# Adding up the squares of the residual chunks on POOL instead of VectorE in the three stages ahead of the seven-product FFNs

**Trace summary.** One profiled execution on the slowest core, in us unless ns is written; L12 is line 12 of the kernel. 1 busy time (PEld: TensorE's weight loads), 2 busy tenths in 40 slices (PEclk: granted clock), 3 DMA queues, 4 the chain that ended last, 5 costly groups with the idle time before them and its releaser, 6 DMA issues.

```text
span 2803.4 us, 40913 instructions
## 1 busy us (share of the span) xinstructions
PE 2754.4 (98%) x15824; PEld 2347.0 (84%) x15824; DVE 1604.3 (57%) x2870; ACT 1394.2 (50%) x2468; POOL 1136.5 (41%) x637
## 2 busy tenths in 40 slices
PE   9999999999999998999999998999999999899999
PEld 7888888777778887999888877999887777899887
DVE  5333354655554368777444549777437667877633
ACT  4332234555655545656335656556335565655523
POOL 4444442322235334554432224554444334455543
PEclk9999999999999999999999999999999999999999
DMA  4443242222223222333321112333322342233322
GB/s 162 157 137 127 93 155 71 77 84 79 79 83 121 83 76 87 110 105 107 100 80 55 61 44 89 106 106 113 100 86 90 110 131 91 87 106 106 115 85 83
DMA packets 92905, 276.01 MB, mean 98 GB/s; under 512 B 15239, under 2 KB 21639, under 8 KB 92072
## 3 DMA queue, kind: packets, MB, share of 16 engines
q1 hardware_dynamic: 82796, 257.10, 27.8%
q0 software_dynamic: 9440, 15.16, 1.6%
q10 hardware_dynamic: 476, 1.12, 0.1%
HBM read 271.13 MB, written 10.58 MB: 100 GB/s over the span
## 4 chain that ended last, share of the span: by engine, by line
PE 89%; DVE 8%; ACT 2%; issue 1%; DMA 0%; SPq 0%; DVEq 0%; ACTq 0%
PE bank L609 10%; PE bank L610 10%; PE bank L611 10%; PE bank L680 8%; PE bank L935 7%; PE bank L681 7%; PE bank L682 7%; PE bank L939 7%; PE bank L937 7%; PE bank L1231 1%; PE bank L962 1%; PE bank L1003 1%; PE bank L989 1%; DVE h_lo L2429 1%; DVE t_full L2441 1%
## 5 line engine op out<-in xcount | busy, mean ns | idle before, releaser
L3206 POOL TENSOR_TENSOR w_lo<-raw,w_hi 128x1024 fp32r<-128x1024 f32 (+1 forms) x290 | 754.4, 2606 | 1203.1 <-ACT w_hi L1524 1203.1
L1524 ACT ACTIVATE w_hi<-raw 128x1024 fp32r<-128x1024 f32 (+1 forms) x292 | 328.4, 1129 | 681.5 <-PE bank L611 525.5
L3219 POOL TENSOR_TENSOR lo_s<-raw_s,hi_s 128x512 fp32r<-128x512 f32 x198 | 260.6, 1316 | 296.8 <-ACT hi_s L1580 234.1
L935 PE MATMUL bank<-a_hi,w_hi 128*128 128x512 f32 x808 | 323.2, 400 | 3.1 <-DVE a_lo L2553 2.4
L939 PE MATMUL bank<-a_lo,w_hi 128*128 128x512 f32 x808 | 318.8, 394 | 0.0
L937 PE MATMUL bank<-a_hi,w_lo 128*128 128x512 f32 x808 | 317.1, 392 | 0.0
L609 PE MATMUL bank<-h_hi,w_hi 128*128 128x512 f32 x704 | 274.2, 390 | 1.6 <-DVE h_lo L2429 1.6
L610 PE MATMUL bank<-h_hi,w_lo 128*128 128x512 f32 x704 | 273.9, 389 | 0.0
L611 PE MATMUL bank<-h_lo,w_hi 128*128 128x512 f32 x704 | 273.9, 389 | 0.0
L680 PE MATMUL bank<-b_hi,hi_s 128*128 128x256 f32 x792 | 226.8, 286 | 16.6 <-issue 8.9
L609 PE MATMUL bank<-a_hi,w_hi 128*128 128x512 f32 x600 | 234.4, 391 | 0.0
(11 more groups left out here) (428 smaller groups left out, 6301.0 us busy)
## 6 DMA issues: line engine op xcount, KB each, us to landing
raw<-in_w SPq DMA_DIRECT2D x228, 512.0 KB, 3.3
raw<-in_w SPq DMA_DIRECT2D x64, 704.0 KB, 4.0
u_raw<-in_ws SPq DMA_DIRECT2D x66, 512.0 KB, 3.7
raw_s<-in_ws SPq DMA_DIRECT2D x132, 256.0 KB, 3.2
bias_rows<-bias_table POOLq DMA_DIRECT2D x4, 2048.0 KB, 30.2
strip<-bias_rows SPq DMA_DIRECT2D x16, 448.0 KB, 4.1
cw<-in_cw POOLq DMA_DIRECT2D x4, 1024.0 KB, 6.3
terms<-forget_cumsum SPq DMA_DIRECT2D x8, 512.0 KB, 8.4
```

The costliest lines, as they stand in the source:

```text
L935: mm(dst, high[:, w], hi[:, b], start=b == 0, stop=False)
L1524: act(w_hi[HI[v]][:, 0:nk * P], raw[LO[v]][:, 0:nk * P], ACT.Copy).then_inc(sem("w_hi_ready"), 1)
L3206: eng.tensor_tensor(w_lo[LO[v]][:, 0:nk * P], raw[LO[v]][:, 0:nk * P], w_hi[HI[v]][:, 0:nk * P].bitcast(F32), ALU.subtract).then_inc(sem(" ...
L3219: eng.tensor_tensor(lo_s[i][:, :], src, hi_s[i][:, :].bitcast(F32), ALU.subtract).then_inc(sem(done), 1)
```

**Timings so far.**

| what | before |
|---|---|
| time, median of 3 runs (lowest to highest) | 2806.82 us (2806.61 to 2807.42) |
| the profiled execution | 2805.16 us, its span 2803.4 us |
| busy share of the span | PE 98%, DVE 57%, ACT 50%, POOL 41% |
| chain that ended last | PE 89%, DVE 8%, ACT 2%, issue 1% |
| granted TensorE clock, mean | 0.993 |
| the three stages, first `x` (L2435) | at 1054.78, 1679.67 and 2353.20 us |

**Reference program.**

```python
def rmsnorm(x, g):
    y = x * lax.rsqrt(jnp.mean(x * x, axis=-1, keepdims=True) + EPS)
    return y * g

x = x + (g_nsa * o_nsa + g_conv * o_conv + g_mem * o_mem) @ w_out      # update "wo0"
x = x + 0.5 * swiglu_ffn(rmsnorm(x, ffn2_norm_g), ffn2_w_in, ffn2_w_out)   # FFN 1
...
h = h + merge_heads(mix) @ sb_w_o[i]                                   # update "sb_o"
h = h + swiglu(rms_norm(h, ffn_norm_g[i]), ffn_w_gu[i], ffn_w_d[i])    # FFN 2
...
h = h + merge_heads(mix) @ fox_w_o[j]                                  # update "fox_o"
h = h + swiglu(rms_norm(h, ffn_norm_g[i]), ffn_w_gu[i], ffn_w_d[i])    # FFN 3
```

**Change tried.** The add of a chunk's square to `sqsum` leaves VectorE's loop over the chunks and goes to POOL's `pairs`. There it stands behind the unit whose `w_lo` POOL makes for the same chunk; the adds of chunks 5, 6 and 7 stand behind `a11(0)` and ahead of `a12(0)`. The five units that are worked off inside the loop are taken out of the `rests` call ahead of it. The memset of `sqsum` stays on VectorE, and `sqsum_done` is given by POOL.

```diff
--- before.py
+++ after.py
@@ -2456,13 +2456,6 @@
                         eng.scalar_tensor_tensor(out=b2_lo[:, j, :], in0=x[:, k, :], scalar=vcol(gain, k),
                                                  in1=b2_hi[:, j, :].bitcast(F32), op0=ALU.mult, op1=ALU.subtract)\
                             .then_inc(sem("lo_done"), 1)
-                    wait("x_squared", squares0[name] + k + 1)
-                    if k:
-                        wait("square_added", squares0[name] + k)
-                    eng.tensor_tensor(sqsum[:, :], sqsum[:, :], squares[k % 2][:, :], ALU.add).then_inc(sem("square_added"), 1)
-                    if k == NCH - 1:
-                        wait("square_added", squares0[name] + NCH)
-                        eng.sem_inc(sem("sqsum_done"), 1)
                     wait("hi_done", tb + 2 * k + 2)
                     if k < 4:
                         eng.tensor_tensor(t1_lo[:, k, :], t1_full[:, k, :], t1_hi[:, k, :].bitcast(F32), ALU.subtract)\
@@ -3211,6 +3204,14 @@
                 for v in range(a, min(b, NU)):
                     rest(v)
 
+            def add_square(f, k):
+
+                name = BEFORE[f]
+                eng.wait_ge(sem("x_squared"), squares0[name] + k + 1)
+                if k:
+                    eng.wait_ge(sem("square_added"), squares0[name] + k)
+                eng.tensor_tensor(sqsum[:, :], sqsum[:, :], squares[k % 2][:, :], ALU.add).then_inc(sem("square_added"), 1)
+
             def pairs(f):
 
                 def low(what, t, src, high, done):
@@ -3232,7 +3233,14 @@
                 def s4(t):
                     low("s4", t, raw_s[slot(f, "s4", t)][:, :], "c_hs4", "c_l4")
 
-                a11(0)
+                for k in range(NCH):
+                    if k < 5:
+                        rest(U0[BEFORE[f]] + 3 + k)
+                    if k == 5:
+                        a11(0)
+                    add_square(f, k)
+                eng.wait_ge(sem("square_added"), squares0[BEFORE[f]] + NCH)
+                eng.sem_inc(sem("sqsum_done"), 1)
                 a12(0)
                 s4(0)
                 a22(0)
@@ -3274,9 +3282,9 @@
             eng.wait_ge(sem("conv_done"), NCH)
             eng.wait_ge(sem("out_taken"), NCH)
             eng.dma_start(memx[:, :, :], mem_t).then_inc(sem("mem_in"), 16)
-            rests(U0["qmem"] + 3, U0["ffn1_out"])
+            rests(U0["qmem"] + 3, U0["wo0"] + 3)
             pairs(1)
-            rests(U0["ffn1_out"], U0["ffn2_out"])
+            rests(U0["ffn1_out"], U0["sb_o"] + 3)
             pairs(2)
             rests(U0["ffn2_out"], U0["ffn2_out"] + 3)
 
@@ -3298,7 +3306,7 @@
             for c in range(NCH):
                 mask_terms(c)
                 rests(U0["fox_kv"] + 3 + 2 * c, U0["fox_kv"] + 5 + 2 * c)
-            rests(U0["fox_kv"] + 19, U0["ffn3_out"])
+            rests(U0["fox_kv"] + 19, U0["fox_o"] + 3)
             pairs(3)
             rests(U0["ffn3_out"], U0["ffn3_out"] + 3)
             eng.wait_ge(sem("tmp_ready"), split_base["ffn3"] + NF)
```

**Forecast.** VectorE was taken to bound the stages; 3 x 7.0 = 21.0 us on the profiled 2805.16 us gives 2826.2, and the median's 1.66 us more gives 2827.8, said as 2828. Range: 2814 to 2834 us.

**Effect.** Slower: a run takes 0.73% more time than it did.

| | before | after |
|---|---|---|
| time, median of 4 runs (lowest to highest) | 2806.72 us (2806.61 to 2807.42) | 2826.96 us (2826.76 to 2828.0) |
| ratio, 95% interval | | 1.0073 (1.0061 to 1.0086) |
| span of the profiled execution | 2803.4 us | 2824.9 us |
| first `x` to last `b_lo`, three stages | 44.39, 44.38, 44.39 us | 47.90, 47.94, 47.94 us |
| first `x` to p2 of the second tile | 60.00, 59.89, 59.39 us | 66.20, 66.54, 66.25 us |

The changed kernel is 20.2 us slower; 2828 was predicted. The three stages account for it: their lengths up to p2 of the second tile sum to 179.3 us before and 199.0 us after, 19.7 us more. The profiled spans differ by 21.5 us. Of the remaining 1.8 us, 1.6 us come from the first load of `x`, which took 6.11 us in the one profiled execution and 7.72 us in the other. That has nothing to do with the change.

The account below looks back on a forecast made before the run.

Parts of the forecast that it names:

- VectorE bounds the stage: First x to last b_lo: VectorE has no gaps, busy about 43.8 of 44.5 us, and TensorE waits for it.
- POOL holds VectorE: A VectorE instruction with all operands in SBUF waits while a two-input POOL instruction runs; each add holds it 1.23 us.
- The gain of the removed adds: VectorE, up to the eighth x: 4 x 0.42 + 3 x 0.3 = 2.6 us won per stage.
- The delay at the eighth x: Replay of the four queues through the chunks: the eighth x ends 4.4 us later than before.
- its tie: Chunk 0: t_lo arrives together with the next w_lo and is held until 1062.5; x of chunk 1 2.8 us late.
- my row of 1.5 to 4.4: Predicted delays of x from chunk 2 on: 1.5, 1.7, 2.4, 3.5, 3.9 and 4.4 us.
- The moved a12(0): POOL's a12(0) behind the last add: all four blocks of p2 follow it, and p6 starts 7.0 us later.
- Rival 3: The order alone costs, and holding is about half the count: 3.5 to 5 us a stage, 2817 to 2822; 20%.
- 1 and 2: Rivals: adds hold nobody, about 2806, 7%; the same with the clock staying at its upper level, 2796, 5%.
- The clock: TensorE in p7, half at the low clock before: nothing taken; wholly low adds 0.5 us.
- the case "0.6 us go": If p7 runs wholly at the high clock, 0.6 us go.
- The sum: Three stages, each 7.0 us longer up to the start of p6: 21.0 us in all.

Follow-up runs that it names:

- e1: Kernel before with the eight adds of squares per stage left out (sum set to a constant), POOL's order as before: 2800.81 us, ratio 0.9981.
- e3: Changed kernel with its adds left out (POOL only counts, sum set to a constant), order kept: 2806.69 us, ratio 1.0000.
- e5: Changed kernel with each POOL add over 256 of the 512 tokens, the other half of the sum a constant: 2813.33 us, ratio 1.0026.
- e7: Kernel before with only the adds of chunks 1 to 4 on POOL, each waiting for the chunk's last low part: 2803.48 us, ratio 0.9990.
- e8: Kernel before with the adds of chunks 1 to 4 on POOL, without a wait for the chunk's last low part: 2813.31 us, ratio 1.0026.
- e6: Changed kernel with each POOL add replaced by a one-input copy of the square, same size and place: 2810.56 us, ratio 1.0016.
- e2: Kernel before, adds still on VectorE, but POOL's a12(0) and what follows wait for the last chunk's square: 2811.37 us, ratio 1.0017.
- e9: Changed kernel with a22(0) ahead of s4(0) on POOL behind the last add: 2825.57 us, ratio 1.0066.

**Why the prediction was right, and where it was not.**

**VectorE bounds the stage: right.** It was busy for 46.76 of 47.94 us after, held time included. e1 shows that work taken from it shortens the stage.

**POOL holds VectorE: right, and it is most of the cost.** The adds on POOL cost 6.8 us a stage in the order of the change (e3 to changed). Of these, 5.4 us are there at the start of the eighth `x` and are holds; 1.1 us lie between it and p2 and are the add of chunk 7 in front of `a12(0)`. I had the rule that POOL holds VectorE from long instructions beside `w_lo` in the kernel before; e5 shows it by size, and the pair e7 and e8 by timing. I called it a rule for two-input POOL instructions, which was too narrow (e6).

**The gain of the removed adds: mis-sized.** The term was 2.6 us up to the eighth `x`. Measured with nothing put in its place, it was 1.66 us (x8 from 40.38 to 38.72). Four times 0.42 us did not add up, since what is won ahead of a `w_lo` is waited off behind it.

**The delay at the eighth x: 4.4 us predicted, 3.7 measured.** The step that failed is in chunk 0. I let `t_lo` lose its tie against the second `w_lo`, so `x` of chunk 1 would be 2.8 us late. In the trace `t_lo` starts at 1061.60 and the `w_lo` at 1061.71, so `t_lo` goes first, and `x` starts 5.37 us behind the first one in place of 4.93, 0.44 us late. I had written that the delay "ends up nearly the same" either way; from chunk 1 to 7 it is 0.4, 0.8, 1.0, 1.7, 2.7, 3.2 and 3.7 us, each 0.7 us below my row of 1.5 to 4.4 from chunk 2 on, so I put these 0.7 us down to the tie. That is inferred: no run turns the tie the other way. The steps from chunk to chunk behind it were right within 0.2 us. One place was wrong: in chunk 2 the add holds `b_lo` (1.51 us), and not L2442, which takes 2.37 us beside the `w_lo`.

**The moved a12(0): right in place, and smaller by itself than it looked.** TensorE waits 7.76 us on a POOL `lo_s` ("about 8 us" was predicted). p2 starts 4.34 us behind the end of the eighth `x` (1105.64 - 1101.30); 4.2 us were predicted. Still, the order alone costs 1.5 us a stage (e2). It looks larger in the changed kernel, where the holds push everything behind it, and the last add stands in front of it. Rival 3 of the prediction, order and half the holding at 3.5 to 5 us a stage, is thus out; so are 1 and 2, since the holds are seen on every chunk.

**The clock: nothing was taken for it, and it gives 0.9 us a stage back.** In the first stage it went up within p6 (matmuls 0.21 us apart up to 1109.86, and 0.12 us apart from 1110.13), and p7 ran wholly at 2.4 GHz (granted clock 1.00 from 1111.0 to 1112.9). Before, half of p7 ran at 1.2 GHz in the first two stages, and none of it in the third. From the first matmul of p6 to the last of p7 it was 5.32, 5.24 and 4.72 us before, and 4.24, 4.37 and 3.91 us after. That is the way of the case "0.6 us go".

**The load of u_raw: missed, and it costs 0.9 us a stage.** I named who waits for `s4(0)`, `a22(0)` and `a11(1)` on TensorE and VectorE, but not the load that starts when `a22(0)` has read its buffer. From the last matmul of p7 to p2 of the second tile it was 9.4 us in each stage before, and 10.15, 10.32 and 10.49 us after; with the wait gone, in e9, it is 9.4 us again.

**The sum.** 21.0 us were predicted: 3 x 7.0, all of it up to the start of p6. There 6.6 us a stage were measured (45.25 us behind the first `x` before, 51.84 after). The eighth `x` takes 0.7 us off; 0.15 us come on between its end and p2 (4.35 us in place of 4.2), where POOL is idle for 0.24 us between the last add and `a12(0)` (1103.91 to 1104.15), and 0.1 us in p2 (2.73 in place of 2.6 us). Behind the start of p6 the clock gives back 0.9 us and the load takes 0.9 us. So a stage is 6.6 us longer, 19.7 us in all. The mechanism was right, and its size up to p6 within 0.4 us. That nothing had to be added behind p6 is in part luck, since the prediction took the clock at nothing and did not know of the load. They also hang together: the end of the stage follows the later of p7 and the load, so with the load landing where it does, a p7 that ends earlier only makes the wait longer.

**What to carry to other kernels.**

Before an instruction is moved to POOL to relieve VectorE, look at what VectorE does at that moment: in these traces, while POOL ran, VectorE's instructions that worked from SBUF alone waited, and those with an operand in PSUM did not. Moving eight adds of 0.68 us on VectorE to 1.3 us each on POOL made the stage 6.6 us longer. Moving four of them, with a wait that puts them beside PSUM work, made it 0.9 us shorter. And where an instruction is put into a fixed queue, follow each one behind it to what it frees as well as to who waits for it, the DMA loads among them.

**What the runs showed of the hardware.**

- A one-input copy on POOL (128x512, 0.61 us) holds VectorE too: `b_lo` beside it 0.83 and 1.14 us in place of 0.47 and 0.74 (e6). The Trainium skill's page GPSIMD Engine Reference, section Specifications, speaks of SBUF interfaces shared with VectorE and limits on VectorE's side only; e6 agrees.
- At a boundary the two engines take turns. In the kernel after, POOL's add behind a `w_lo` took 1.33 to 1.49 us in place of 1.27 without one, and each time a VectorE instruction had been waiting for the `w_lo` and ended within that add. Of three combinations on VectorE in chunk 4, each waited for one POOL instruction:

```profile
1081.29 2.38 DVE L2449 SCALAR_TENSOR_TENSOR z_even<-x,vec,t_full 128x256 f32<-128x256 f32 x1
1083.71 1.40 DVE L2451 SCALAR_TENSOR_TENSOR z_even<-x,vec,z_even 128x256 f32<-128x256 f32 x1
1085.03 1.51 DVE L2453 SCALAR_TENSOR_TENSOR z_even<-x,vec,z_even 128x256 f32<-128x256 f32 x1
```
